# One block of programs for a recurrence and the layers behind it, with an output product that starts on attention's half

**Profiler page.** One profiled execution on the slowest core, in us unless ns is written; L12 is line 12 of the kernel. 1 busy time (PEld: TensorE's weight loads), 2 busy tenths in 40 slices (PEclk: granted clock), 3 DMA queues, 4 the chain that ended last, 5 costly groups with the idle time before them and its releaser, 6 DMA issues. The chain is left out here.

```text
span 2886.1 us, 39162 instructions
## 1 busy us (share of the span) xinstructions
PE 2754.6 (95%) x16698; PEld 2249.6 (78%) x16698; DVE 1424.6 (49%) x1771; ACT 1004.7 (35%) x1388; POOL 1153.8 (40%) x503
## 2 busy tenths in 40 slices
PE   7899999887999999998999999998999999999997
PEld 6778887676888888777888888886887778888785
DVE  4974337675467345763625343105477555233422
ACT  4232234133333322446323333222325543222541
POOL 3434443531444444473444444444234323322342
PEclk9999999988999999999999999999999999999998
DMA  5445322100333323222222333334556222222232
GB/s 193 144 142 151 101 93 80 45 4 22 117 114 128 104 99 93 83 88 73 88 95 95 95 95 99 99 95 151 197 143 184 76 68 88 81 66 66 73 95 73
DMA packets 115213, 288.37 MB, mean 100 GB/s; under 512 B 34832, under 2 KB 46032, under 8 KB 114384
## 3 DMA queue, kind: packets, MB, share of 16 engines
q1 hardware_dynamic: 115040, 285.87, 31.4%
HBM read 261.94 MB, written 26.25 MB: 100 GB/s over the span
## 5 line engine op out<-in xcount | busy, mean ns | idle before, releaser
L428 POOL TENSOR_TENSOR weight_ring_r<-weight_ring,weight_hi_r 128x1024 fp32r<-128x1024 f32 (+2 forms) x412 | 1041.0, 2527 | 1607.4 <-ACT weight_hi_r L421 1607.4
L421 ACT ACTIVATE weight_hi_r<-weight_ring 128x1024 fp32r<-128x1024 f32 (+2 forms) x412 | 447.7, 1088 | 1492.4 <-PE acc L631 1118.8
L625 PE MATMUL acc<-p_r,weight_hi_r 128*128 128x512 f32 x1776 | 701.1, 395 | 31.8 <-ACT weight_hi_r L421 19.4
L626 PE MATMUL acc<-scr_r,weight_hi_r 128*128 128x512 f32 x1120 | 440.1, 393 | 0.0
L631 PE MATMUL acc<-p_r,weight_ring_r 128*128 128x512 f32 x1776 | 436.9, 389 | 0.0
L625 PEld LDWEIGHTS acc<-p_r,weight_hi_r 128*128 128x128 f32 x1776 | 336.6, 190 | 106.2 <-ACT weight_hi_r L421 20.7
L626 PE MATMUL acc<-p_r,weight_hi_r 128*128 128x512 f32 x1008 | 392.2, 389 | 0.0
L631 PEld LDWEIGHTS acc<-p_r,weight_ring_r 128*128 128x128 f32 x1776 | 333.9, 188 | 69.5
L626 PEld LDWEIGHTS acc<-scr_r,weight_hi_r 128*128 128x128 f32 x1120 | 212.9, 190 | 46.3 <-issue 2.9
L880 DVE SCALAR_TENSOR_TENSOR x<-acc,x 128x512 f32<-128x512 f32 x56 | 36.9, 688 | 382.6 <-PE acc L631 382.5
L625 PE MATMUL acc<-scr_r,weight_hi_r 128*128 128x512 f32 x544 | 219.9, 404 | 2.2 <-ACT weight_hi_r L421 2.2
(11 more groups left out here) (548 smaller groups left out, 3816.5 us busy)
## 6 DMA issues: line engine op xcount, KB each, us to landing
weight_ring<-in_weights SPq DMA_DIRECT2D x372, 512.0 KB, 3.5
weight_ring<-in_weights SPq DMA_DIRECT2D x32, 704.0 KB, 4.0
weight_ring<-in_weights SPq DMA_DIRECT2D x8, 640.0 KB, 3.8
s_inner<-p SPq DMA_DIRECT2D x16, 256.0 KB, 4.4
s_outer<-p SPq DMA_DIRECT2D x16, 256.0 KB, 4.7
s_inputs<-p SPq DMA_DIRECT2D x16, 256.0 KB, 2.6
p<-s_inputs SPq DMA_DIRECT2D x8, 512.0 KB, 5.4
p<-s_inner SPq DMA_DIRECT2D x8, 512.0 KB, 7.4
```

The costliest lines, as they stand in the source:

```text
L421: self.nc.scalar.activation(self.r.weight_hi[:, ahead, 0:width], self.weight_ring[:, r, 0:width], ACT.Copy)\
L428: self.nc.gpsimd.tensor_tensor(rest, raw, hi, ALU.subtract).then_inc(self.weights_split, 1)
L625: pe.matmul(product.out(b, m), hi, op.hi(kx), start=kx == 0, stop=False)
L626: pe.matmul(product.out(b, m), hi, op.lo(kx), start=False, stop=False)
```

**Starting point.**

- median of 3 runs: 2889.28 us
- the profiled execution's own time: 2887.84 us
- its span: 2886.1 us
- mean granted TensorE clock: 0.979
- PE (TensorE matmul) busy: 2754.6 us (95%)
- DVE (VectorE) busy: 1424.6 us (49%)
- ACT (ScalarE) busy: 1004.7 us (35%)
- POOL (GpSimd) busy: 1153.8 us (40%)

**Computes.**

```python
y_rec = (group_norm(recurrence(...)) * ln_w + ln_b + bonus) * gate    # features 0 to 511
y_att = attention(q, k, v, sinks)                                     # features 512 to 1023
x = x + concatenate([y_rec, y_att]) @ w_out                           # "mix_out" below
x = x + 0.5 * ffn2(norm(x))                                           # "ffn2_up", "ffn2_down"
```

**Change tried.** The recurrence's programs and those of the second part become one block: `rwkv_stage` returns five functions, one per engine, which `block2` calls at the head of its own. `mix_out` becomes a `HalvesProduct`: its eight steps run in the order (block, half) = (0,1) (1,1) (0,0) (1,0) (2,1) (2,0) (3,1) (3,0), half 1 being attention's, with all eight banks and the first blocks in banks 4 to 7. Its first step stands between the last chunk and the turn of the recurrence's output. ScalarE rounds attention's chunks within the last chunks of the recurrence, and each of the recurrence's chunks as VectorE has gated it; GpSimd, not VectorE, makes the rests of these inputs. Attention's pieces move: the first scores one level later, its scaling by GpSimd one level later and behind that level's factors, the last unit from the chunks to the unit products. In the start, VectorE does both halves of `RW_TM` ahead of both of `RW_TT`. The load of the second part's constants moves behind `mix_out`.

```diff
+class HalvesProduct(Product):
+    STEPS = ((0, 1), (1, 1), (0, 0), (1, 0), (2, 1), (2, 0), (3, 1), (3, 0))
+    INPUTS = (4, 5, 6, 7, 0, 1, 2, 3)
...
+    def slots(self, pe, free):
+        core, g, op = self.core, self.g, self.op
+        for t, (b, half) in enumerate(self.STEPS):
+            s = self.first + t
+            pe.wait_ge(core.weights_rounded, s + 1)
+            if half:
+                free(b)
+            for m in range(g.mb):
+                for k in range(g.kc):
+                    kx = half * g.kc + k
+                    if b == 0 and m == 0:
+                        pe.wait_ge(core.input_split, self.split(kx))
+                    hi = core.r.weight_hi[:, s % AHEAD, k * g.cols + m * P:k * g.cols + m * P + P]
+                    pe.matmul(self.out(b, m), hi, op.hi(kx), start=half == 1 and k == 0, stop=False)
+                    pe.matmul(self.out(b, m), hi, op.lo(kx), start=False, stop=False)
+            pe.wait_ge(core.weights_split, s + 1)
...
 rwkv_stage, TensorE:
-                if n == 0:
-                    pe.wait_ge(q["tt_start"], 2)
-                    att.pe_keys(pe)
-                else:
-                    att.pe_scores(pe, n)
+                if n:
+                    att.pe_scores(pe, 0 if n == 1 else n)
...
+                    if n == 0 and d == 0:
+                        pe.wait_ge(q["tt_start"], 2)
+                        att.pe_keys(pe)
+                    elif n == 0:
                         att.pe_values(pe)
-                    elif n == 0:
-                        att.pe_scores(pe, 0)
+                    elif n == 1 and d == 0:
+                        att.pe_scores(pe, 1)
...
-                if k in (1, 7):
-                    att.pe_scores(pe, 5 + k // 6)
+                if k in (1, 5, 9):
+                    att.pe_scores(pe, 5 + k // 4)
...
-                if c == 0:
-                    att.pe_scores(pe, 7)
-                elif c % 2:
-                    att.pe_out(pe, 4 + c // 2)
-                else:
-                    att.pe_turn(pe, 4 + c // 2)
+                if c in (0, 2, 4):
+                    att.pe_out(pe, 5 + c // 2)
+                if c in (1, 3):
+                    att.pe_turn(pe, 6 + c // 2)
+            pe.wait_ge(q["o_read"], NLC)
+            next(mix_slots(pe, q["outs"], att.q["o_read"]))
             for d in range(2):
                 pe.wait_ge(q["normed"], d + 1)
                 products(2 * d, d, at(RW_TM), identity, TOKENS, FEATURES).then_inc(q["turned"], 1)
...
 rwkv_stage, ScalarE:
             att.act_kv(act)
+            core.open_rounds(act, flow)
...
+                if c in (5, 6):
+                    act.wait_ge(att.q["o_read"], UNITS - 6 + c)
+                    for k in (2 * c - 6, 2 * c - 5):
+                        core.split_hi(act, out1, k)
             act.wait_ge(q["var"], 1)
             a(s2, s2, ACT.Sqrt).then_inc(q["std"], 1)
+            next(rounds(act))
+            for k in range(PAIRS):
+                act.wait_ge(q["outs"], k + 1)
+                core.split_hi(act, out1, k)
...
 rwkv_stage, GpSimd (behind a level's two factors):
                 if n == 0:
                     att.pool_queries(pool)
-                else:
-                    att.pool_scale(pool, n - 1)
-            for u in range(N - 1, UNITS):
-                att.pool_scale(pool, u)
+                    next(rests(pool))
+                elif n >= 2:
+                    att.pool_scale(pool, n - 2)
+            att.pool_scale(pool, 3)
...
+            def low(k):
+                pool.wait_ge(core.input_rounded, out1.split(k))
+                nc.gpsimd.tensor_tensor(out1.op.lo(k), out1.op.x(k), out1.op.hi(k), ALU.subtract).then_inc(core.input_split, 1)
+            for k in range(PAIRS, DC):
+                low(k)
+            next(rests(pool))
+            for k in range(PAIRS):
+                low(k)
...
 block2, ScalarE and VectorE:
-            core.open_rounds(act, flow)
-            for k in range(DC):
-                core.split_hi(act, out1, k)
+            recurrence[2](act)
...
-            for k in range(DC):
-                core.split_lo(dve, out1, k)
+            recurrence[4](dve)
```

More of the change, by code:

```diff
@@ L698, in __init__ @@
         self.blocks = sum(core.gemms[n].blocks for n in names)
-        self.first, self.n = self.g.first, self.blocks * self.g.q
+        self.first, self.n, self.shift = self.g.first, self.blocks * self.g.q, 0
         self.end = self.first + self.n
@@ L706, in done, with __init__, weights_at, last_step @@
         return self.first + (b + 1) * self.g.q
+class HalvesProduct(Product):
+    STEPS = ((0, 1), (1, 1), (0, 0), (1, 0), (2, 1), (2, 0), (3, 1), (3, 0))
+    INPUTS = (4, 5, 6, 7, 0, 1, 2, 3)
+    def __init__(self, core, names, op):
+        super().__init__(core, names, op, source=self.weights_at, banks=BANKS)
+        self.shift = BANKS // 2
+    def weights_at(self, b, sub):
+        block, half = self.STEPS[2 * b + sub]
+        return self.first + 2 * block + half
+    def last_step(self, b):
+        return self.STEPS.index((b, 0))
+    def done(self, b):
+        return self.first + self.last_step(b) + 1
+    def split(self, k):
+        return self.inputs + self.INPUTS.index(k) + 1
+    def slots(self, pe, free):
[14 more added lines that the diff above has]
+            pe.wait_ge(core.weights_split, s + 1)
+            for m in range(g.mb):
+                for k in range(g.kc):
+                    lo = core.r.weight_ring[:, s % RING, k * g.cols + m * P:k * g.cols + m * P + P]
+                    mm = pe.matmul(self.out(b, m), lo, op.hi(half * g.kc + k), start=False, stop=half == 0 and k == g.kc - 1)
+            mm.then_inc(core.products_done, 1)
+            yield t
 class Flow:
@@ L724, in __init__ @@
             for b in range(product.blocks):
-                banks = [(at + m) % product.n_banks for m in range(mb)]
+                banks = [(at + m + product.shift) % product.n_banks for m in range(mb)]
                 at += mb
@@ L746, in source @@
                 return product.first + (b if product.order is None else product.order[b]) * product.g.q + sub
+        g = self.core.gemms["mix_out"]
+        if g.first <= s < g.first + g.n:
+            block, half = HalvesProduct.STEPS[s - g.first]
+            return g.first + g.q * block + half
         for name, order in REORDERED.items():
@@ L1915, in dve_sum, with rwkv_stage @@
         v.reciprocal(rs, rs).then_inc(self.q["sums"], 1)
-def rwkv_stage(core):
+def rwkv_stage(core, flow, out1, mix_slots, rounds, rests):
     nc, p, scr, h, acc, small = core.nc, core.p, core.scr, core.h, core.acc, core.small
     names = ("step", "a", "ts", "a_read", "tm_start", "tt_start", "atn", "y", "y_read", "zm", "zt", "tm", "tt", "unit", "unit_act", "unit_dve",
-             "w", "w_read", "sa", "sa_read", "s", "s_new", "opened", "closed", "o", "o_read", "squares", "var", "std", "normed", "turned", "raised")
+             "w", "w_read", "sa", "sa_read", "s", "s_new", "opened", "closed", "o", "o_read", "squares", "var", "std", "normed", "turned", "raised", "outs")
     q = {n: core.sem(f"rs_{n}") for n in names}
@@ L1955, in rwkv_stage @@
     att = Attention(core)
[L1956 to L1989, removed]
-                    if n == 0:
-                        pe.wait_ge(q["tm_start"], d + 1)
-                    else:
[L1993 to L1996, removed]
-                if n == 0:
@@ new lines, in on_sync, with on_tensor, products @@
+    def on_sync(sp):
+        att.load_sinks(sp)
+    def on_tensor(pe):
+        mm = pe.matmul
+        def products(bank, d, left, right, source, to, turned=None):
+            for c in range(NLC):
+                for j in range(2):
+                    for i, own in ((2 * d, j), (2 * d + 1, j if source == TOKENS else 1 - j)):
+                        rows = lane(source, i, own)
+                        ins = mm(acc[lane(to, i, own), bank + i % 2, at_c(c)], left(i)[rows, at_c(c)], right(i, c)[rows], start=True, stop=True)
+                    if turned is not None:
+                        ins = mm(acc[head[1 - j], turned, at_c(c)], left(i)[head[j], at_c(c)], right(i, c)[head[j]], start=True, stop=True)
+            return ins
+        at = lambda base: lambda i: p[:, base + i, :]
+        chunk = lambda f: lambda i, c: f(i)[:, at_c(c)]
+        ym1 = lambda i: scr[:, i, :]
+        identity = lambda i, c: eye
+        centring = lambda i, c: C("centring")
+        products(0, 0, at(RW_B), chunk(at(RW_K)), FEATURES, FEATURES, turned=turned_bank[0]).then_inc(q["a"], 1)
+        products(2, 0, at(RW_K), chunk(at(RW_B)), FEATURES, FEATURES).then_inc(q["ts"], 1)
+        products(4, 1, at(RW_B), chunk(at(RW_K)), FEATURES, FEATURES, turned=turned_bank[1]).then_inc(q["a"], 1)
+        pe.wait_ge(q["a_read"], 1)
+        products(0, 1, at(RW_K), chunk(at(RW_B)), FEATURES, FEATURES).then_inc(q["ts"], 1)
+        for n in range(N):
+            for d in range(2):
```

(288 more changed lines are left out.)

195 lines of the change are left out of this document (1 added, 194 removed).

**Effect.** Run time went down by 0.92%.

The changed kernel takes 2865.39 us (median of 4 runs, 2861.13 to 2867.34), the kernel before 2890.77 us in the runs beside it. The ratio is 0.9908, 95% interval 0.9891 to 0.9924: faster by 22 to 32 us.

The account below looks back on a forecast made before the run. TensorE was taken to bound the kernel (95% busy), but a chain of small steps around the change. The join's 17 us and the recurrence's 8 gave 2889 - 17 - 8 = 2864 us, range 2853 to 2876.

Parts of the forecast that it names:

- the join: From attention's last product to `mix_out`'s last block read: step 0 fills the norm's time, step 1 the gating's; 17 us earlier.
- the recurrence: TensorE's six waits for GpSimd's masked factors, 11.9 us: scaling goes behind the factors, first level's vector work starts sooner; 8 us gained.
- the 3.9 us that were set against the waits: In the recurrence: another attention unit in the well-filled unit products, plus GpSimd's weights' rest and ScalarE's rounding there; not sized separately.
- step 1 covers the gating, the rounding and GpSimd's rests of the other half: In `mix_out` after the two turns: step 1 hides this work, so seven steps from 704.5 end near 742.7.
- The way to slower: At twelve unit products and eight chunks, earlier attention pieces make TensorE wait 2 us each: 40 us against 17, 2912 us; slower 0.03.

**Why the prediction was nearly right in sum, and off in both terms.**

The main cause of the measured 25 us (2890.77 to 2865.39) is that TensorE no longer waits in two places, and that its clock no longer falls there. In the four levels of the recurrence it had waited 11.9 us for GpSimd's masked factors, and it waits for none of them now: the levels went from 58.7 to 45.6 us. At the join to `mix_out` it had waited 3.3 us for the norm and 9.9 us for the gating, the end of the block and the rests, and 2.6 us in four waits are left: the join went from 63.7 to 48.7. With GpSimd's scaling alone put back ahead of the level's factors, the levels took 60.7 us again and the kernel 2876.07 us; with the recurrence's new order alone and the join as before, it took 2872.88 us, where the kernel before took 2893.64 beside these two.

- The prediction forecast 2864 us, 17 from the join and 8 from the recurrence. The stages gave 15 and 13. The two errors have opposite signs, and of the stages' 28 us the whole time shows 25, so that the sum came within 2 us is luck. The 28 us do lie within the interval of the whole (22 to 32).
- The term that was mis-sized is the recurrence's. TensorE waited 11.9 us for GpSimd's factors, and the prediction counted 8 of these as gain ("I count 8 us of gain of the 11.9"). TensorE's idle time over the whole recurrence did fall by 7.9 us (its four windows less the busy time: 23.9 before, 16.0 after); as the 3.9 us that were set against the waits had not been worked out, so good a fit is partly luck. What was left out is the clock, which the join's term had taken into account. Over the levels TensorE's granted clock was 0.85 of full speed before and 1.00 after, and about the same products took 46.4 us busy before (1510 records) and 41.5 after (1493): 5 us more of gain. With the scaling alone put back, they took 47.5 us (1489 records). In the kernel before, TensorE was busy for only 1.97 us of each 4 from 584 to 592 us, and from 592 to 596 the granted clock was 0.51, the lower of its two levels. The Trainium skill, "TensorE: Matmul & The Clock Gate", section "What's actually happening", says that "the default state is throttled, and activity releases the throttle", with 1.2 GHz as the lower level and 2.4 as the full one; the trace agrees, 0.86 with the waits put back and 1.00 without them.
- What the prediction set against that gain was partly elsewhere. The attention unit that moved into the unit products cost 4.6 us there, and the chunks that it left took 3.6 less. GpSimd's weights' rest and ScalarE's first rounding, which the prediction named beside the unit products, ran in the recurrence's start (573.11 and 557.80 us). The new vector order there gained little in the joined block (28.9 to 28.0 us); without those two, in the kernel with the new order alone, the start took 25.5.
- The join was right in mechanism: `mix_out`'s step 0 took 5.67 us beside the norm where 5.5 were forecast, and the turn 2.0, where the sum had taken 3. It was 2 us too large because of "step 1 covers the gating, the rounding and GpSimd's rests of the other half". Step 1 did not cover them: GpSimd took 6.43 us for the four rests, and step 2 took 8.09 us (702.25 to 710.34) instead of 5.46.
- That the headline of the change, attention's half first beside the norm, carries the join is half true. With the steps in their natural order behind the turn, the joined kernel's join took 57.6 us of 63.7; attention's half first brought 5.1 more, and the place beside the norm 3.7. That last part does not show in whole times: with the step put behind the turn the kernel took 2864.32 us.
- What lies behind did only shift: from the read of `mix_out`'s last block to the end, 2126.6 us before and 2127.2 after.
- The way to slower, attention's pieces making TensorE wait at every unit product and chunk, did not come: among the unit products its waits for attention's VectorE work are 2.2 us in three, the longest 1.5, and among the chunks there are none.

**What to carry to other kernels.**

An engine's queue is in order, so work off the critical path that waits for a late input holds up work behind it that is ready (with the scaling put back, GpSimd stood idle for 12.6 us ahead of the factors). Put what the bottleneck waits for ahead of it; here attention's scaling came a level later, and no wait of TensorE for it shows. A wait of TensorE, where it is the bottleneck, is to be priced with the clock that it loses, from the granted clock of that stretch; here 13 us came back in the levels where the idle time was 8. And where two halves of an input come ready at different times, the half that is early can fill the wait for the late one, but the rests of the late half then have to be made in time.

**What the runs showed of the hardware that was not expected.**

A VectorE instruction on 4 elements of each partition can take about as long as a GpSimd instruction on 1024. Here are rows of VectorE's timeline in the changed kernel, and then of GpSimd's:

```profile
584.55 1.23 DVE L1949 TENSOR_TENSOR h<-acc,cst 128x1024 f32<-128x1024 f32 x1 [2.45 <-PE acc L1863]
...
588.66 0.16 DVE L1959 TENSOR_TENSOR small<-small 128x4 f32<-128x4 f32 x1
...
595.03 2.03 DVE L1959 TENSOR_TENSOR small<-small 128x4 f32<-128x4 f32 x1
597.10 2.27 DVE L1960 TENSOR_TENSOR small<-small 128x4 f32<-128x4 f32 x1
...
696.78 2.11 DVE L2306 TENSOR_TENSOR h<-p 128x512 f32<-128x512 f32 x1
...
699.59 0.69 DVE L2306 TENSOR_TENSOR h<-p 128x512 f32<-128x512 f32 x1
```

```profile
594.70 4.66 POOL L2207 TENSOR_TENSOR p<-p,cst 128x1024 f32<-128x1024 f32 x2
...
695.96 2.39 POOL L428 TENSOR_TENSOR weight_ring_r<-weight_ring,weight_hi_r 128x1024 fp32r<-128x1024 f32 x1 [7.39 <-ACT weight_hi_r L421]
```

The same operation on 128x4 elements takes 0.16 us alone and 2.03 and 2.27 beside GpSimd's two factors, and ends about where each of these ends (the second at 599.36; the first, by half of the pair's 4.66 us, at about 597.0). The first gating product took 2.11 us beside the weights' rest, and 0.69 us once that was done. GpSimd then stood idle for 1.29 us before the first rest of the late half, so by these rows this may be one reason why these rests came late; no run shows it alone. The Trainium skill, "SBUF — State Buffer", section "Who interferes with whom", says that a VectorE instruction with two inputs in SBUF contends with a GpSimd instruction that reads SBUF, that the ports which the two share are an exclusive lock, and that the order of issue decides who waits; the trace agrees with these numbers. A VectorE product with one input in PSUM kept its 1.2 us: L1949 took 1.23 us at 584.55, while GpSimd's factors ran from 582.62 to 587.31.
